# A hand-ordered two-layer mixer backbone: the order of each engine within a step written anew, and a convolution's blocks placed per engine

## What was changed

A's blocks get a place of their own on each engine, and a quarter starts every six places, two steps, where it was seven. Within a step:

- PE: `out` moves behind the first place and `OS`; the second half's `KV` moves ahead of the scores.
- ACT: the exponentials, the output norm and `o_acc` move ahead of `lf_t`; both `act_states` move behind the second place, the second half first; both `act_decays` and the `v_tm` copies move to the step's end.
- DVE: the state update comes ahead of `vm`; the first place ahead of `k_t` and `o_acc`; the masked scores `PT` behind `kh`; the output gate ahead of the second place; the scan of stage f behind it.
- POOL: the halo follows DVE's places.

```diff
-A_AT, A_PER, C_AT = 3, 7, 38
+A_AT, A_PER, C_AT = 3, 6, 38
+
+A_PE = (0, 0, 2, 3, 4, 5, 6, 5, 7, 9, 11, 11, 14)
+A_DVE = (0, 0, 1, 3, 4, 5, 6, 5, 6, 9, 10, 10, 13)
+A_ACT = (0, 0, 2, 3, 4, 6, 6, 6, 7, 8, 10, 10, 13)
...
-def a_place(s, i):
+def a_place(s, i, at):
 
     n = 3 * s + i - A_AT
-    return [(g, n - A_PER * g) for g in range(NG) if 0 <= n - A_PER * g < 13]
+    return [(g, o) for g in range(NG) for o in range(13) if at[o] == n - A_PER * g]
...
     if b is not None:
         pe_KV(K, l, b, 0)
-    if c is not None:
-        pe_out(K, l, c)
     pe_fill(K, l, s, 0)
     if d is not None and second(d):
         pe_OS(K, l, d)
+    if c is not None:
+        pe_out(K, l, c)
     if b is not None:
+        pe_KV(K, l, b, 1)
         pe_SC(K, l, b)
-        pe_KV(K, l, b, 1)
     if a is not None:
         pe_Q(K, l, a)
...
     act_fill(K, l, s, 0)
-    if b is not None:
-        act_states(K, l, b, 0)
...
+    act_fill(K, l, s, 1)
     if b is not None:
         act_states(K, l, b, 1)
-    if a is not None:
-        act_decays(K, l, a, 1)
-    act_fill(K, l, s, 1)
...
+        act_states(K, l, b, 0)
...
     act_fill(K, l, s, 2)
+    if a is not None:
+        act_decays(K, l, a, 1)
+        act_decays(K, l, a, 0)
...
+    if b is not None:
+        dve_states(K, l, b, 0)
     if a is not None:
         dve_vm(K, l, a)
-    if b is not None:
-        dve_states(K, l, b, 0)
...
+    dve_fill(K, l, s, 1)
+    if f is not None:
+        dr = JOBS[f][1]
...
     dve_fill(K, l, s, 2)
...
-    for g, o in a_place(s, 0):
+    for g, o in a_place(s, 0, A_DVE):
         pool_fill_a(K, l, g, o)
```

More of the change, by code:

```diff
@@ L1256, in act_step @@
     act_fill(K, l, s, 0)
-    if b is not None:
-        act_states(K, l, b, 0)
+    if a is not None:
+        act.wait_ge(S["scan"], (l, a))
+        if a >= 2:
+            act.wait_ge(S["kh"], (l, a - 2))
+            act.wait_ge(S["dk"], (l, a - 2))
+        act.e.activation(out=K.e1[a % 2][:], in_=K.sg_t[a % 2][:], func=AF.Exp).then_inc(*S["e1"].up((l, a)))
+        act.wait_ge(S["scan"], (l, a))
+        if a:
+            act.wait_ge(S["kh"], (l, a - 1))
+            act.wait_ge(S["kp"], (l, a - 1))
+        act.e.activation(out=K.em_t[:], in_=K.sg_t[a % 2][:], func=AF.Exp, scale=-1.0).then_inc(*S["em"].up((l, a)))
+    if d is not None and second(d):
+        act.wait_ge(S["osum"], (l, d))
+        if d != 4:
+            act.wait_ge(S["ob"], (l, d - 1 if d != 12 else 7))
+        act.e.activation(out=K.r_t[:], in_=K.ps[K.bank[("OS", l, d)]][:], func=AF.Ln, bias=mp(K, "epsD"), scale=1.0 / 64).then_inc(*S["oln"].up((l, d)))
+        act.wait_ge(S["oln"], (l, d))
+        act.e.activation(out=K.r_t[:], in_=K.r_t[:], func=AF.Exp, scale=-0.5).then_inc(*S["orec"].up((l, d)))
     if c is not None and not second(c):
@@ L1310, in act_step @@
     act_fill(K, l, s, 2)
+    if a is not None:
+        act_decays(K, l, a, 1)
+        act_decays(K, l, a, 0)
+    if f is not None and f < 4:
+        for i in (2 * f, 2 * f + 1):
+            act.wait_ge(S["zv"], (l, i))
+            act.e.activation(out=K.v_tm[:, 2 * i:2 * i + 2, :].rearrange("p a b -> p (a b)"), in_=K.ps[K.bank[("V", l, i)]][:], func=AF.Copy).then_inc(
+                *S["vtm"].up((l, i)))
 def act_norm(K, tag, g):
@@ L1532, in dve_fill @@
         dve_mod(K, *mb, K.bank[("mod",) + mb])
-    for g, o in a_place(s, i):
+    for g, o in a_place(s, i, A_DVE):
         if o == 11:
@@ L1552, in dve_step @@
         dve.e.tensor_tensor(out=K.wlo[:], in0=cp(K, f"caw{l}", 31, 31), in1=K.whb[:], op=ALU.subtract).then_inc(*S["wlo"].up(l))
+    if b is not None:
+        dve_states(K, l, b, 0)
     if a is not None:
         dve_vm(K, l, a)
-    if b is not None:
-        dve_states(K, l, b, 0)
[L1557 to L1561, removed]
+    dve_fill(K, l, s, 0)
     if f is not None:
@@ L1568, in dve_step @@
                             scalar2=K.omlt[:, l, dr * 2 + p:dr * 2 + p + 1], op0=ALU.mult, op1=ALU.add).then_inc(*S["k"].up((l, f)))
-    dve_fill(K, l, s, 0)
-    if b is not None:
[L1571 to L1576, removed]
-        dve_states(K, l, b, 1)
[L1578 to L1582, removed]
+    if c is not None and second(c):
+        sl = GS[JOBS[c][2]]
+        dve.wait_ge(S["out"], (l, c, 1))
+        dve.wait_ge(S["oacc"], (l, first_job(c)))
+        dve.e.tensor_tensor(out=K.o_acc[:, sl], in0=K.o_acc[:, sl], in1=K.ps[6][:], op=ALU.add).then_inc(*S["oadd"].up((l, c)))
+    if b is not None:
+        dve_states(K, l, b, 1)
     if a is not None:
+        dve.wait_ge(S["em"], (l, a))
+        dve.wait_ge(S["k"], (l, a))
+        dve.e.tensor_tensor(out=K.em_t[:], in0=K.em_t[:], in1=K.k_t[a % 2][:], op=ALU.mult).then_inc(*S["kp32"].up((l, a)))
         endc = 31 if JOBS[a][1] == 0 else 0
@@ L1605, in dve_step @@
             *S["ob"].up((l, d)))
+    dve_fill(K, l, s, 1)
+    if f is not None:
+        dr = JOBS[f][1]
+        dve.wait_ge(S["lnf"], (l, f))
+        dve.wait_ge(S["k"], (l, f))
+        dve.e.tensor_tensor_scan(out=by_dir(dr, K.sg_t[f % 2][:]), data0=mp(K, "rmask"), data1=by_dir(dr, K.lf_t[:]), initial=0.0, op0=ALU.mult, op1=ALU.add).then_inc(
+            *S["scan"].up((l, f)))
     dve_fill(K, l, s, 2)
```

42 lines of the change are left out of this document (13 added, 29 removed).

## The computation

```python
def token_mixers(h, s0, rows, lb, p):
    z = h @ p["w_in"]
    a_val, a_gate, q, f_fw, f_bw, i_in, g_out, c_b, c_c, c_x, d_in, merge = split(z)
    u = a_val * sigmoid(a_gate)                              # mixer A
    u = along_grid(depthwise_conv(u, conv_a_w)) + conv_a_b   # width 31
    y_a = silu(layernorm(u)) @ w_out_a
    y_b, s_final = hgrn2_branch(q, f_fw, f_bw, i_in, g_out, s0, lb, norm_g, w_out_b)   # mixer B
    u = along_grid(depthwise_conv(c_c * c_x, conv_c_w))      # mixer C, width 3
    y_c = (c_b * u) @ w_out_c
    ...
    merged = sum(gates[..., j, :] * y_j for the four y)
    return merged @ w_o, s_final

def hgrn_chunk_scan(q, logf, v, s0):       # chunks of 32 tokens, both directions
    o_intra = einsum(masked scores of q, k with decay inside a chunk, v)
    S_next = dec * S + kv                  # state, chunk after chunk
    o_inter = einsum(q * exp(cumulated logf), S at the chunk's start)
    return o_intra + o_inter, s_final
```

## The kernel as it stood

| | before |
|---|---|
| runs shown, median (range) | 2733.22 us (2732.84 to 2889.7) |
| profiled execution: device time | 2731.24 us |
| its span on the slowest core | 2730.2 us |
| spans of the eight cores | 2721.8 to 2730.2 us |
| busy: PE, DVE, ACT, POOL | 85%, 50%, 36%, 25% of the span |
| layer 0: steps 1 to 16 | 141 to 543 us |
| layer 1: steps 1 to 16 | 1452 to 1853 us |

### Profiler output for the unedited kernel

One profiled execution on the slowest core, in us unless ns is written; L12 is line 12 of the kernel. 1 busy time (PEld: TensorE's weight loads), 2 busy tenths in 40 slices (PEclk: granted clock), 3 DMA queues, 4 the chain that ended last, 5 costly groups with the idle time before them and its releaser, 6 DMA issues.

```text
span 2730.2 us, 35612 instructions; the slowest of 8 cores (2721.8 to 2730.2 us)
## 1 busy us (share of the span) xinstructions
PE 2331.5 (85%) x11809; PEld 1046.9 (38%) x12024; DVE 1357.1 (50%) x1882; ACT 974.5 (36%) x1399; POOL 690.9 (25%) x761
## 2 busy tenths in 40 slices
PE   2487877688999899999987787677899999999997
PEld 1233333233444344444434333333344444444443
DVE  1568876668333612321366887666743362122225
ACT  2666666422222411011147575843222242101111
POOL 2431111057443400000143111103754440000011
PEclk9789988899999999999989998789999999999998
DMA  9111132122313144112261122212231122222224
GB/s 222 39 19 28 25 52 48 30 45 36 89 32 92 25 70 71 34 33 41 71 141 19 19 34 49 51 24 35 47 93 29 39 65 43 43 35 39 39 36 124
DMA packets 36291, 143.55 MB, mean 53 GB/s; under 512 B 13200, under 2 KB 13968, under 8 KB 27408
## 3 DMA queue, kind: packets, MB, share of 16 engines
q0 software_dynamic: 18544, 95.79, 21.0%
q1 hardware_dynamic: 17568, 45.47, 5.3%
HBM read 218.15 MB, written 18.87 MB: 87 GB/s over the span
## 4 chain that ended last, share of the span: by engine, by line
PE 61%; DVE 19%; issue 10%; ACT 7%; DMA 1%; DVEq 1%; POOL 1%; ACTq 0%; another core or an unknown queue 0%; POOLq 0%
PE ps L715 40%; PE ps L1087 11%; DVE acc L1462 5%; PE ps L1045 4%; PE ps L1027 2%; DVE wk L1660 1%; DMA wp<-wt 1%; ACT Sbd L1131 1%; PE ps L612 1%; DVE ntmp L694 1%; DVE PT L1576 1%; DVEq L54 1%; PE ps L794 1%; DVE vm L1400 1%; DVE wk L1668 1%
## 5 line engine op out<-in xcount | busy, mean ns | idle before, releaser
L715 PE MATMUL ps<-h,wp 128*128 128x512 bf16 x6122 | 1460.4, 390 | 203.0 <-POOL h L635 36.3
L715 PEld LDWEIGHTS ps<-h,wp 128*128 128x128 bf16 x6272 | 611.1, 100 | 987.7 <-issue 327.9
L1810 DVE TENSOR_TENSOR act<-ps,sil 128x512 bf16<-128x512 f32 x176 | 121.4, 692 | 482.2 <-PE ps L715 472.9
L1371 ACT ACTIVATE sil<-ps 128x512 f32<-128x512 f32 x176 | 104.6, 597 | 642.3 <-PE ps L715 642.3
L1359 ACT ACTIVATE sg<-ps 128x512 f32<-128x512 f32 x256 | 152.9, 597 | 447.8 <-PE ps L715 315.3
L1087 PE MATMUL ps<-act,wp 128*128 128x512 bf16 x1381 | 304.1, 379 | 5.5 <-DVE act L1810 4.1
L543 POOL DMA_DIRECT2D wp<-wt x120 | 66.4, 554 | 806.3 <-PE ps L715 609.9
L1748 DVE SCALAR_TENSOR_TENSOR x<-ps,mod,x 128x512 f32<-128x512 f32 x192 | 144.1, 751 | 241.8 <-PE ps L1087 191.8
L1087 PEld LDWEIGHTS ps<-act,wp 128*128 128x128 bf16 x1408 | 137.5, 98 | 171.1 <-issue 5.9
L1462 DVE SCALAR_TENSOR_TENSOR acc<-upad,cpk_sb,acc 128x512 f32<-128x512 f32 x240 | 181.6, 757 | 22.6 <-DVE acc L1462 0.9
L1728 POOL TENSOR_TENSOR mt<-mt,pr 128x512 f32<-128x512 f32 x96 | 137.9, 1437 | 172.0 <-DVE pr L1703 171.1
(11 more groups left out here) (164 smaller groups left out, 2311.1 us busy)
## 6 DMA issues: line engine op xcount, KB each, us to landing
wp<-wt POOLq DMA_DIRECT2D x52, 1024.0 KB, 10.3
wp<-wt POOLq DMA_DIRECT2D x48, 512.0 KB, 6.3
x<-xT SPq DMA_DIRECT2D x8, 2048.0 KB, 16.9
wp<-wt POOLq DMA_DIRECT2D x16, 704.0 KB, 7.4
xs<-x SPq DMA_DIRECT2D x4, 2048.0 KB, 7.3
x<-xs SPq DMA_DIRECT2D x4, 2048.0 KB, 13.8
yT<-yb SPq DMA_DIRECT2D x32, 256.0 KB, 3.2
wp<-wt POOLq DMA_DIRECT2D x4, 768.0 KB, 11.1
```

Source lines behind the costliest of these rows:

```text
L715: i = K.pe.e.matmul(K.ps[bank][:], lhsT=wt[:, off + kc * step:off + kc * step + 128], rhs=K.h[:, kc, GS[g]], start=(kc == 0), stop=(kc == ...
L1371: act.e.activation(out=K.sil[u % 2][:], in_=K.ps[2 * (u % 2)][:], func=AF.Silu).then_inc(*S["fsil"].up((l, hf, jj, g)))
L1810: dve.e.tensor_tensor(out=K.ffa[:, jj, GS[g]], in0=K.ps[2 * (u % 2) + 1][:], in1=K.sil[u % 2][:], op=ALU.mult).then_inc(*S["fact"].up((l, ...
```

## Timing with the edit

The edit saved 1.2% of the run time.

The changed kernel takes 2698.4, 2698.8 and 2701.6 us in its undisturbed runs, against 2731.7 to 2733.2 for the kernel before on the same chip: a ratio of 0.988, 95% interval 0.9866 to 0.9894. That is 1.2% faster and within the 2% called "same"; the forecast was 2692 (2666 to 2724). The profiled execution took 2701.64 us with a span of 2700.6, against 2731.24 and 2730.2.

The account below looks back on a forecast made before the run. No engine is full; each step is part DVE work, part waiting. Gains of 20.8 us (layer 0: 7.6 + 3.7 + 9.5) and 19.7 (layer 1: 6.0 + 4.2 + 9.5) off 2731.2 give 2691, forecast 2692, range 2666 to 2724.

Parts of the forecast that it names:

- Steps 1 and 2: Quarter 0's gate no longer waits for a second ACT place: gain 7.6 us in layer 0, 6.9 in layer 1.
- Steps 3 to 8: Mixer A's quarters on six places: even steps DVE-bound, odd ones ending on ACT; 174.4 us against 164.7, a loss of 10.
- the 1.2 for three slow state products: Steps 3 to 8: 1.2 us added for a slow PE state product at three even starts.
- Steps 9 to 12: With most of A's work done earlier, these steps take 67.6 us against 81.0.
- the 3 us added for slow products and hand-overs: Steps 9 to 12: added to the steps' sum of 64.6 us, giving 67.6.
- a loop over `khT`: Floor of steps 9 to 12: `khT`, state product, DVE to second `St`, `Sbd`, `kp`, two `decx`; 13.6 us with hand-overs.
- ACT's new tail takes over: Rival: ACT's later `decx` and `Sbd` set 20 more steps, costing 60 us: 2750; chance 0.10 for 2728 and up.
- Steps 13 to 16: Mixer C: step 13 25.4 us for 30.9, step 14 28.8, step 15 to last `uc_out` 28.5; gain 9.5 a layer.
- PE's order ahead of `out`: Steps 13 to 16: PE issues mixer C's products ahead of `out`, part of the 9.5 us gain a layer.
- Start: Steps -1 and 0: taken as nothing, -1 to +1 us a layer; layer 1's start delayed by 0.9.
- PE's clock in odd steps: PE waits some 5 us for DVE's modulation add ahead of the first value product; slack there, so nothing charged.
- The loads: ACT table loads priced at 1.3 us; the page's drain would add 14, sum 2705; double-loads rival, chance 0.03.

Follow-up runs that it names:

- The moved taps: Changed kernel with two of a quarter's 31 taps moved from the first place of even steps to the second of odd ones; one run of 2692.67 us.
- The added exponential: Changed kernel with one further 128x512 exponential on ACT in each of steps 3 to 12, which nothing reads; 2701.18 us, ratio 0.9886.
- the earlier `Sbd`: Changed kernel with ACT's `Sbd` of the first half put behind `lf_t`, ahead of the second place; 2685.87 us, ratio 0.9825.
- products added and `Sbd` earlier: Changed kernel with 28 unread PE products a layer around step 14 and first-half `Sbd` ahead of ACT's second place; 2683.12 and 2686.84 us, ratio 0.9783.

## Review

### Why the prediction was right, and where it was not

The run came out 6 to 10 us above the forecast and inside its range, but the sum held by terms that missed in both directions. (The working gives 2690.7 and 2.0, so 2692.7, put down as 2692.) Against the profiled execution the forecast was a gain of 40.5 in the two layers; its span fell by 29.6.

- **Steps 1 and 2**: gain 7.6 and 6.9 in the working; measured 57.5 to 49.0 and 57.0 to 49.1, so 8.5 and 7.9. Right, and due to either half of the change.
- **Steps 3 to 8**: 174.4 forecast, 174.2 and 173.8 measured, the single steps within 1.1 in layer 0 (24.9, 29.2, 27.6, 31.3, 28.9, 31.3 for 24.9, 29.0, 28.4, 31.0, 30.0, 31.0). That the sum fits to 0.2 is in part luck: with the 1.2 for three slow state products counted at their end (two of them were slow, 1.06 us for 0.62), the odd steps came out 0.7 longer together, and the even ones 0.8 shorter. The moved taps show the even steps to be DVE's row. The added exponential shows step 5 to be ACT's in both layers and step 7 in layer 1 (0.9; in layer 0 only 0.2); step 3 grows with either edit, so there both rows are nearly full.
- **Steps 9 to 12**: 67.6 forecast, 67.2 and 67.1 measured. Singly they took 18.7, 18.4, 15.7 and 14.4 for 18.5, 16.5, 15.5 and 14.1, so most of the 3 us added for slow products and hand-overs went to step 10, where ACT waits 4.21 for PE's `out`. The size is right, the mechanism half: I walked a loop over `khT`, the state product, two `St` and ACT's tail. Step 12 is that loop: ACT waits 1.62 for the second `St`, one more exponential adds nothing, and the earlier `Sbd` gains 0.8 and 2.0. Steps 9 and 11 are a row of ACT's work (the exponential adds 0.4 and 0.5), and in step 11 a shorter tail gains at most 0.1.
- **The rival "ACT's new tail takes over"** did not come. That ACT's old order, without that tail, costs 46 us does not price it, since the wait for PE's `out` is in that number; beside PE's old order the new ACT order gains 7.
- **Steps 13 to 16**, the term that failed: a gain of 9.5 forecast in each layer (82.7 in layer 0), 88.3 and 86.5 measured, so a gain of 3.9 and 6.9 (from 92.2 and 93.4). Step 13 was to wait 2.6 ahead of the third `ucp` and waited 4.33, since PE made the products behind a wait of 2.30 us partly at the 1.2 GHz level; I had charged no slow clock there, having a row only for a wait of 5.4. Step 14 was to stay at 28.8, with 1.8 for the low clock in it, and took 31.0 and 30.0: that clock costs some 3 (27.9 where it held, 31.0 where it did not), and `sgl` behind four `Sbd`, to which I gave no time beyond what the step had before, another 1.3. From step 15 on it took 29.9 and 28.9 for 28.5. With products added and `Sbd` earlier the stretch takes 83.5 and 81.2.
- **PE's order ahead of `out`** matters in mixer C, as the working had it: without it the stretch takes 92.2 and 90.7.
- **Start**: taken as nothing in layer 0; step 1 begins 3.5 us later there, and 2.2 later for 0.9 in layer 1. Of the 3.5, 2.5 stand before step 0, and no run shows them to be the change's: the first `ps` lies between 109.4 and 114.5 on the eight cores before and between 111.2 and 115.6 after. The remaining 1.0 is in step 0, from which the earlier `Sbd` takes 3.3; of the 2.2 in layer 1 it takes back 0.6, and where the rest comes from stays open.
- **PE's clock in odd steps**: PE waits 3.52 us in step 5 for DVE's modulation add, and its 24 products then take 8.29, so that `upad` comes 1.54 behind `ulo`, where I wrote less than 1. That step still ends on ACT (above), so it costs nothing there, as said.
- **The loads**: in step 11 the load of 1.28 at 409.66 is followed by `ua_out` at 410.96, 0.02 behind its end. By the Trainium skill, "ScalarE: Activation LUTs", section "What ACT_TABLE_LOAD costs", a drain of about 1.38 us follows each load; here too the trace does not agree, and the measurement decides.

The misses add up: mixer C −5.6 and −2.6, starts −3.5 and −1.3, steps 1 and 2 +1.9, steps 3 to 12 +1.7, outside the steps and rounding −1.5, together −10.9.

### What to carry to other kernels

Before pricing a stretch as a chain, look whether one engine's rows in it have gaps: where they have none, only less work shortens it, and reordering pays only where it carries work into a wait of the same engine. Two orders that belong together, here PE's later `out` and ACT's later `Sbd`, have to be judged as one edit: singly one can cost what the pair gains. And a load that alternates between two engines from step to step, as here, can be levelled by moving a couple of instructions between the steps. Last, a mean clock over a step does not tell which products were slow: look at those that the next engine waits for, and compare cores of one execution.
